# Removing a 32-byte allocation ahead of the weight buffers in on-chip memory

## What was changed

The change removes one declaration. GAP1 is a tensor of 128 partitions by 8 float32 numbers, 32 bytes in each partition; no instruction reads or writes it. Without it, every tensor declared behind it starts 32 bytes lower: WB0 moves from address 56,896, a multiple of 64, to 56,864, a multiple of 32 alone. HH, HL, CM, CB and VC keep their addresses. No instruction is added, removed or reordered.

```diff
         HH, HL = sb("HH", 128, 8, NT, dt=F32R), sb("HL", 128, 8, NT, dt=F32R)
         CM, CB, VC = sb("CM", 128, CMAIN.shape[1]), sb("CB", 128, CBF.shape[1], dt=BF16), sb("VC", 128, 3, 128)
-        sb("GAP1", 128, 8)
         WB = [sb(f"WB{i}", 128, 8, 256) for i in range(NW)]
         WH = [sb(f"WH{i}", 128, 8, 256, dt=F32R) for i in range(NH)]
         WL = [sb(f"WL{i}", 128, 8, 256, dt=F32R) for i in range(NH)]
```

## The computation

```python
    x = x + mixed @ w_out[l]
    ...
    h = rms_norm(x, norm_ffn_g[l])
    x = x + jnp.square(jax.nn.relu(h @ w_ff1[l])) @ w_ff2[l]
...
    m = (jax.nn.sigmoid(ga) * ((ya * jax.nn.silu(za)) @ w_branch[0])
         + jax.nn.sigmoid(gb) * ((yb * jax.nn.silu(zb)) @ w_branch[1])
         + jax.nn.sigmoid(gc) * ((yc * jax.nn.silu(zc)) @ w_branch[2]))
    return m @ w_o
```

## Where the time went without the edit

| | before |
|---|---|
| median of 3 runs | 2594.57 us (2591.9 to 2594.79) |
| the profiled execution | 2594.79 us, span 2593.0 us |
| mean granted TensorE clock | 0.966 of full speed |
| TensorE matmul busy | 2451.7 us, 95% |
| TensorE weight load busy | 1980.1 us, 76% |
| VectorE busy | 1180.4 us, 46% |
| ScalarE busy | 915.5 us, 35% |
| GpSimd busy | 532.6 us, 21% |
| DMA | 200.60 MB, mean 77 GB/s |

### Profiler output for the unedited kernel

One profiled execution on the slowest core, in us unless ns is written; L12 is line 12 of the kernel. 1 busy time (PEld: TensorE's weight loads), 2 busy tenths in 40 slices (PEclk: granted clock), 3 DMA queues, 4 the chain that ended last, 5 costly groups with the idle time before them and its releaser, 6 DMA issues.

```text
span 2593.0 us, 34190 instructions
## 1 busy us (share of the span) xinstructions
PE 2451.7 (95%) x14039; PEld 1980.1 (76%) x14039; DVE 1180.4 (46%) x1849; ACT 915.5 (35%) x1576; POOL 532.6 (21%) x381
## 2 busy tenths in 40 slices
PE   6887898899999999999999999999989999999998
PEld 5665666677788876778877888888866688888886
DVE  3745545354433445562257313323456634733432
ACT  3325543242222234552246211123335533632223
POOL 3004222040200221231004110022332210321023
PEclk8997899899999999999999999999889999999998
DMA  5231143145443321001210122113121023023232
GB/s 167 65 116 33 34 137 118 56 151 174 131 138 103 100 71 41 26 17 49 82 41 2 49 74 66 57 60 111 44 85 33 26 65 114 9 66 106 81 109 87
DMA packets 195740, 200.60 MB, mean 77 GB/s; under 512 B 15832, under 2 KB 189624, under 8 KB 195330
## 3 DMA queue, kind: packets, MB, share of 16 engines
q1 hardware_dynamic: 191106, 178.23, 22.3%
q10 hardware_dynamic: 4480, 20.19, 2.0%
HBM read 187.92 MB, written 10.49 MB: 77 GB/s over the span
## 4 chain that ended last, share of the span: by engine, by line
PE 85%; DVE 7%; ACT 4%; POOL 2%; issue 2%; DMA 1%; ACTq 0%; POOLq 0%; SPq 0%; DVEq 0%
PE PS L720 20%; PE PS L723 20%; PE PS L721 20%; PE PS L838 5%; PE PS L868 4%; PE PS L852 3%; DVE WL L1889 1%; PE PS L799 1%; ACT WH L1318 1%; PE PS L911 1%; PE PS L967 1%; POOL RB L2642 1%; PE PS L938 1%; PE PS L924 1%; PE PS L776 1%
## 5 line engine op out<-in xcount | busy, mean ns | idle before, releaser
L720 PE MATMUL PS<-HH,WH 128*128 128x512 f32 (+3 forms) x2048 | 757.5, 370 | 9.8 <-DVE WL L1889 5.2
L721 PE MATMUL PS<-HL,WH 128*128 128x512 f32 (+3 forms) x2048 | 719.1, 363 | 0.0
L723 PE MATMUL PS<-HH,WL 128*128 128x512 f32 (+3 forms) x2048 | 656.2, 364 | 0.0
L1889 DVE TENSOR_TENSOR WL<-WB,WH 128x2048 fp32r<-128x2048 f32 (+3 forms) x158 | 324.1, 2051 | 659.8 <-ACT WH L1318 651.6
L720 PEld LDWEIGHTS PS<-HH,WH 128*128 128x128 f32 (+1 forms) x2048 | 385.1, 188 | 105.7 <-issue 14.7
L721 PEld LDWEIGHTS PS<-HL,WH 128*128 128x128 f32 (+1 forms) x2048 | 384.9, 188 | 66.1 <-issue 2.9
L1318 ACT ACTIVATE WH<-WB 128x2048 fp32r<-128x2048 f32 (+3 forms) x158 | 265.1, 1678 | 341.3 <-PE PS L723 277.2
L723 PEld LDWEIGHTS PS<-HH,WL 128*128 128x128 f32 (+1 forms) x2048 | 346.4, 188 | 43.1
L2667 POOL TENSOR_SCALAR SA<-SA,ST 128x768 f32<-128x768 f32 (+4 forms) x80 | 142.0, 1776 | 531.5 <-DVE ST L1970 531.5
L2642 POOL TENSOR_TENSOR RB<-RB,SA 128x512 f32<-128x512 f32 (+2 forms) x65 | 88.5, 1362 | 382.5 <-ACT SA L1337 322.4
L1958 DVE TENSOR_REDUCE ST<-PS 128x1 f32<-128x768 f32 (+4 forms) x176 | 129.9, 738 | 71.7 <-PE PS L838 58.2
(11 more groups left out here) (366 smaller groups left out, 3720.1 us busy)
## 6 DMA issues: line engine op xcount, KB each, us to landing
WB<-in_w_in_dram SPq DMA_DIRECT2D x61, 1024.0 KB, 5.3
WB<-in_w_ff_dram SPq DMA_DIRECT2D x32, 1024.0 KB, 5.5
WB<-in_w_mod_dram SPq DMA_DIRECT2D x24, 1024.0 KB, 5.2
WB<-in_w_branch_dram SPq DMA_DIRECT2D x24, 512.0 KB, 3.4
WB<-in_w_o_dram SPq DMA_DIRECT2D x8, 1024.0 KB, 5.2
WB<-in_w_in_dram SPq DMA_DIRECT2D x14, 512.0 KB, 5.1
XTc<-xd ACTq DMA_DIRECT2D x2, 3072.0 KB, 10.0
WB<-in_cmp_w_dram SPq DMA_DIRECT2D x4, 1024.0 KB, 5.6
```

What stands on the lines that cost most here:

```text
L720: pe.matmul(D[0:m, d + o:d + o + w], h, xh[:, o:o + w], start=first, stop=False)
L721: pe.matmul(D[0:m, d + o:d + o + w], h, xl[:, o:o + w], start=False, stop=False)
L723: t = pe.matmul(D[0:m, d + o:d + o + w], lo, xh[:, o:o + w], start=False, stop=last)
L1889: dve.tensor_tensor(b.of(WL[s % NH]), b.of(WB[b.n % NW]), b.of(WH[s % NH]).bitcast(F32), ALU.subtract).then_inc(*done("wl", s))
```

## Measured

The kernel now needs 0.82% more time.

The kernel became slower: 2613.08 us median of 5 runs (2610.78 to 2619.54) against 2594.57 of 5 runs before (2590.59 to 2595.35), a ratio of 1.0082 with a 95% interval of 1.0068 to 1.0095. The profiled execution's span is 2612.6 us, 19.6 more than before. The granted clock is not the reason: its mean is 0.966 of full speed before and 0.969 after.

A forecast was written before the change was run, and what follows sets the result against it. The prediction took TensorE to bound the kernel, busy 2451.7 of 2593.0 us. Moved operands times the cost of their new start summed to 0 to 3 us on its chain, giving 2595 us, range 2588 to 2614.

The forecast's parts named there:

- the forecast's own sum: Instructions whose operands move, times the cost of a start 32 bytes off, as far as it shows on TensorE's chain: 0 to 3 us.
- counter-argument: TensorE reads shifted tiles more slowly (WH loads, FH or YH streams): some 25 us, 2620 us; slower by over 0.2%: 0.31.
- TensorE sets the end: TensorE bounds the kernel: busy 2451.7 of 2593.0 us, and 85% of the chain that ended last is its own work.
- nothing else minds 32 bytes: ScalarE writes to odd starts at no cost (684 against 683 ns); VectorE was expected to keep its fast form.
- Slower transfers: DMA transfers of weight blocks, mostly hidden behind three buffers: any extra time nearly all off the chain.
- 1/16 more transfer time: DMA into shifted weight buffers: 1/16 more for each 1 KB run, estimated at 1.4% of the engines' time.
- The term that was sized at about nothing: TensorE's operands that move: HH (402 ns), FH (396) and YH (392) cost alike while aligned; whole sum 0 to 3 us.

## Review

### Why the prediction was wrong

It forecast no change: 2595 us, with 56% for a time within 0.2% and 31% for a slower one. The time rose by 0.8%, to 2613.08 us. That this lies inside the stated range of 2588 to 2614 is luck: the forecast's own sum came to 0 to 3 us, and the price of its counter-argument, 2620 us, lay outside the range.

**The main cause.** TensorE started the matmuls behind those of the activations HH and HL later because the removal changed the distance between where these rows start in on-chip memory and where the weight tiles start. HH stayed, the weights went down by 32 bytes, and the two no longer agree modulo 64. In stretches in which TensorE is never idle, the step from one matmul of 512 columns to the next went from 228.9 to 233.4 ns. Over the 6253 steps of HH and HL that hold no wait, of 512 and of 256 columns, the loss is 19.8 us, and the profiled spans differ by 19.6. With the weights put back and HH moved by 32 bytes instead the kernel took 2612.91 us; with both moved it took 2591.72, beside 2593.24 for the kernel before, run again with them. Nor is it special to HH: with WL and all behind it moved, so that FH moved and WH did not, a step of FH went from 228.9 to 233.3 ns.

**Right: TensorE sets the end, and nothing else minds 32 bytes.** The prediction said that the change would cost only what shows on TensorE's chain. VectorE's busy time went from 1180.4 to 1181.9 us, ScalarE's from 915.5 to 915.6, and a ScalarE operation into a buffer that had moved still took 684 ns. Slower transfers had a price near zero in the prediction, and so it was: with the load buffers WB alone moved by 32 bytes the kernel took 2593.31 us, a ratio of 0.9999 (0.9989 to 1.0008). The 1/16 more transfer time that the prediction supposed for its estimate shows in no run: the load queue took 22.3% of its engines' time before the change and 22.1% after. The Trainium skill, on the page "SBUF — State Buffer", section "SBUF: two separate sides", has transfers and engines on separate sides of the memory that do not hold each other up; no run here puts that to the test, as moving WB changed only a start.

**Wrong: the sum was made of operands that move.** This is the step that failed. The prediction summed instructions by whether their own operands move and asked what a new start costs each. Its evidence for TensorE was that streams that would stay (HH, 402 ns) and streams that would move (FH 396, YH 392) cost alike before. By their addresses all three stood at the same distance from the weights at that time, 64 modulo 128, so the rows could not show what a changed distance costs. The term that was sized at about nothing measured 19.8 us, and it fell on the rows that did not move: HH lost it, while FH, which moved with the weights, took 174.5 us for its steps before and after.

**The other side was near in time and wrong in its mechanism.** The prediction named slower reads of shifted tiles by TensorE, by longer weight loads or slower FH and YH streams, some 25 us. The time lost is of that size. But a weight load took 188 ns before and after, and FH and YH changed by 0.0 and 0.2 us. Duration rows hide such a loss, since matmuls overlap: the mean of a matmul of HH by WH went only from 402 to 404 ns. Steps between starts, or the number of matmuls in a window of full business (177 to 173 in 40 us), show it.

**What stays open.** Why the distance matters was not shown. Loads and streams of TensorE overlap in time in these stretches (32.8 us of loads beside 40.0 us of matmuls in 40 us), so a conflict of the two reads is a natural reading, but no run took the overlap away. With only the low parts of the weights (WL) and all behind them moved, only one of HH's three products had its operands out of step modulo 64, and HH lost 11.7 us rather than a third of 19.8; so the costs of the products do not add. And with the gap made 96 bytes, so that HH and the weights agree modulo 128 as well, stretches of 512 columns became faster (226.9 ns) and those that alternate 512 and 256 columns slower (175.6 against 173.4 ns in the mean), for a ratio of 1.0023 (1.0011 to 1.0035).

### What to carry to other kernels

Where TensorE is saturated, look at the starts of the streamed tensor and of the weight tiles together: in this kernel they had to agree modulo 64, a distance of 64 modulo 128 was the best of the four tried for the whole kernel, and a wrong one cost up to 2% of a step. A declaration that nothing reads can hold that distance, so removing or resizing any small tensor between the two is a change to the matmuls behind it. To see an effect of a few ns per matmul, count matmuls in a window in which TensorE is never idle, or take steps between starts; mean durations of overlapping instructions showed little of it here.

### What was not expected of the hardware

The step between matmuls depends on the relative start of two operands, not on either start alone: in stretches of 512 columns at a granted clock of 1.00 it was 228.9 ns with both at multiples of 64 (64 apart modulo 128) or both 32 past one, and 233.4 with one of the two moved by 32 bytes, whichever it was. The Trainium skill, on the page "SBUF — State Buffer", section "A bandwidth-pool intuition that's wrong (but worth ruling out)", gives TensorE a second, independent read port for its weight loads. By that alone one would expect no effect of the start of the weights relative to the rows; the measurement decides, and here it has one. ScalarE, VectorE and the DMA into WB showed no cost of a start 32 bytes off a multiple of 64: operations into moved buffers kept their times to within 1 ns (684 and 683 ns on ScalarE), and the kernel with WB alone moved took 2593.31 us, beside 2593.24 before.
